# A float32 transformer stack on one core: the buffers of the weights' low parts moved by 128 bytes

### Which function is being tuned?

```python
def conv_glu(h, w_up, conv_w, conv_b, w_down):
    gate, val = jnp.split(h @ w_up, 2, axis=-1)
    return (jax.nn.silu(dwconv3(gate, conv_w, conv_b)) * val) @ w_down

def swiglu(h, w_gate, w_up, w_down):
    return (jax.nn.silu(h @ w_gate) * (h @ w_up)) @ w_down
...
for l in range(DEPTH):
    h = rmsnorm(x, ffn1_norm[l])
    x = x + 0.5 * swiglu(h, ffn1_w_gate[l], ffn1_w_up[l], ffn1_w_down[l])
    ...
```

### What does the change do?

A pad of 128 bytes per partition (32 words) is put ahead of the ring `w_lo`, and the pad behind it shrinks from 192 bytes to 64. So the four `w_lo` buffers lie 128 bytes further on, and all that is declared behind them stays where it was. A buffer of `w_hi` or `w_lo` is 4,096 bytes long, so that within a ring all buffers have the same address modulo 256. Before, `h` and `act` lie at -64 from `w_hi` and at -64 from `w_lo` (modulo 256); after, at -64 from `w_hi` and at +64 from `w_lo`.

```diff
         raw_lo = [sb(f"raw_lo{n}", [P, 2, D], F32R) for n in range(RAW)]
         w_hi = [sb(f"w_hi{n}", [P, D], F32R) for n in range(RING)]
+        sb("place_lo", [P, 32])
         w_lo = [sb(f"w_lo{n}", [P, D], F32R) for n in range(RING)]
-        sb("place_h", [P, 48])
+        sb("place_h", [P, 16])
         res = [sb("res_x", [P, KD, T]), sb("res_c", [P, KD, T])]
         h_hi = sb("h_hi", [P, KD, T], F32R)
         h_lo = sb("h_lo", [P, KD, T], F32R)
```

### What did one profiled run look like?

The page is one execution under the profiler, slowest core; times in us unless marked ns, Lnnn a source line. Parts: engine busy times, 40 slices in busy tenths (PEclk is TensorE's granted clock), DMA queues, the critical chain, the costliest instruction groups (busy, mean ns, idle before and its releaser), DMA issues.

```text
span 2837.9 us, 51179 instructions
## 1 busy us (share of the span) xinstructions
PE 2604.1 (92%) x20292; PEld 2445.1 (86%) x20292; DVE 1853.1 (65%) x2857; ACT 1415.0 (50%) x2226; POOL 345.5 (12%) x416
## 2 busy tenths in 40 slices
PE   5789998999999887789999888899999988889999
PEld 3575678998999887689999878899999987889999
DVE  6896656766756598867666555666666665566664
ACT  6465655746646644357554433355445443334543
POOL 2340001010010176610000101100000010110000
PEclk8998998999999999999999988999999998899999
DMA  7474413555554322135655422165555542226454
GB/s 297 181 252 171 144 50 120 191 194 177 191 182 158 121 89 75 60 127 199 208 184 187 163 82 90 52 222 172 182 202 192 193 163 80 77 75 221 165 187 139
DMA packets 114372, 441.16 MB, mean 155 GB/s; under 512 B 6832, under 2 KB 7856, under 8 KB 113712
## 3 DMA queue, kind: packets, MB, share of 16 engines
q1 hardware_dynamic: 114224, 439.15, 45.1%
HBM read 438.07 MB, written 1.05 MB: 155 GB/s over the span
## 4 chain that ended last, share of the span: by engine, by line
PE 79%; DVE 13%; ACT 3%; issue 2%; DMA 2%; POOL 0%; SPq 0%; DVEq 0%; ACTq 0%; POOLq 0%
PE bank L455 22%; PE bank L456 22%; PE bank L457 22%; PE bank L1114 2%; DVE w_lo L446 2%; PE bank L1627 2%; PE bank L1129 2%; DMA raw<-in_ada 1%; DVE rstd L1085 1%; DVE raw_lo L537 1%; PE bank L1116 1%; PE bank L1619 1%; PE bank L1137 1%; ACT w_hi L437 1%; DVE hg_w L1463 1%
## 5 line engine op out<-in xcount | busy, mean ns | idle before, releaser
L446 DVE TENSOR_TENSOR w_lo<-raw,w_hi 128x1024 fp32r<-128x1024 f32 (+1 forms) x730 | 886.2, 1223 | 429.3 <-ACT w_hi L437 428.3
L455 PE MATMUL bank<-h_hi,w_hi 128*128 128x256 f32 x3744 | 1076.7, 288 | 45.0 <-DVE h_lo L686 24.6
L456 PE MATMUL bank<-h_lo,w_hi 128*128 128x256 f32 x3744 | 1055.2, 282 | 0.0
L457 PE MATMUL bank<-h_hi,w_lo 128*128 128x256 f32 x3744 | 1054.2, 282 | 0.0
L437 ACT ACTIVATE w_hi<-raw 128x1024 fp32r<-128x1024 f32 (+1 forms) x730 | 753.3, 1038 | 465.8 <-PE bank L457 464.5
L455 PEld LDWEIGHTS bank<-h_hi,w_hi 128*128 128x128 f32 x3744 | 720.2, 192 | 58.6 <-issue 38.9
L456 PEld LDWEIGHTS bank<-h_lo,w_hi 128*128 128x128 f32 x3744 | 719.3, 192 | 0.9
L457 PEld LDWEIGHTS bank<-h_hi,w_lo 128*128 128x128 f32 x3744 | 716.7, 191 | 0.0
L455 PE MATMUL bank<-act_hi,w_hi 128*128 128x256 f32 x1232 | 343.6, 279 | 0.0
L456 PE MATMUL bank<-act_lo,w_hi 128*128 128x256 f32 x1232 | 343.6, 279 | 0.0
L457 PE MATMUL bank<-act_hi,w_lo 128*128 128x256 f32 x1232 | 343.5, 279 | 0.0
(11 more groups left out here) (270 smaller groups left out, 3752.9 us busy)
## 6 DMA issues: line engine op xcount, KB each, us to landing
raw<-in_b_up SPq DMA_DIRECT2D x88, 1024.0 KB, 4.9
raw<-in_up SPq DMA_DIRECT2D x66, 1024.0 KB, 4.9
raw<-in_ada SPq DMA_DIRECT2D x48, 1024.0 KB, 5.0
raw<-in_b_down SPq DMA_DIRECT2D x48, 1024.0 KB, 4.9
raw<-in_down SPq DMA_DIRECT2D x36, 1024.0 KB, 4.9
raw<-in_hg_x SPq DMA_DIRECT2D x16, 1024.0 KB, 4.9
raw<-in_b_gla SPq DMA_DIRECT2D x16, 1024.0 KB, 4.8
raw<-in_b_ga SPq DMA_DIRECT2D x16, 1024.0 KB, 4.9
```

What stands on the lines that cost most here:

```text
L446: dve.tensor_tensor(w_lo[k % RING][:, 0:width], raw[p % RAW][:, place, 0:width], w_hi[k % RING][:, 0:width], ALU.subtract).then_inc(lo_rea ...
L455: pe.matmul(out_ap, a_hi, b_hi, start=start, stop=False)
L456: pe.matmul(out_ap, a_hi, b_lo, start=False, stop=False)
L457: return pe.matmul(out_ap, a_lo, b_hi, start=False, stop=stop)
```

### What were the times without the change?

| | before |
|---|---|
| time, median of 3 runs | 2827.79 us (2825.46 to 2837.35) |
| the profiled execution: time, span | 2839.67 us, 2837.9 us |
| mean granted clock of TensorE | 0.949 |
| PE (matmuls) busy | 2604.1 us, 92% |
| PEld (weight loads) busy | 2445.1 us, 86% |
| DVE (VectorE) busy | 1853.1 us, 65% |
| ACT (ScalarE) busy | 1415.0 us, 50% |
| chain that ended last | PE 79%, DVE 13%, ACT 3%, issue 2%, DMA 2% |

### What did the forecast say?

The prediction took TensorE to bound the kernel where the change acts. It bounded the effect at 22 us either way, expected most of that not to appear, and forecast 2,825 us, range 2,794 to 2,852.

### What happened to the run time?

The kernel now needs 0.83% less time.

| | before | after |
|---|---|---|
| time, median of 5 runs each | 2830.77 us (2825.46 to 2837.35) | 2808.13 us (2806.80 to 2808.94) |
| ratio, with 95% interval | | 0.9917 (0.9899 to 0.9936) |
| the profiled execution: span | 2837.9 us | 2807.1 us |
| mean granted clock of TensorE | 0.949 | 0.951 |
| PE busy | 2604.1 us, 92% | 2571.5 us, 92% |

A forecast was written before the change was run, and what follows sets the result against it.

The forecast's parts named there:

- most likely no change: Whole kernel: a time within 0.5% of before, chance 0.52; faster by over 0.5% had 0.28.
- TensorE bounds the kernel in these stages: Linear layers: runs of triples, each matmul under the next weight load, clock at 1.00, nothing waited for.
- no instruction comes or goes: The change adds and removes no instruction; only the four w_lo buffers move, by 128 bytes.
- VectorE would not matter: VectorE's 730 subtractions, 886.2 us beside TensorE's work: a somewhat shorter or longer one is mostly hidden.
- the pace is not one number at the full clock: Full stretches of TensorE: 112.8 ns a matmul in one, 117.2 ns late in the kernel.
- this bound of 22 us: Loads of w_lo: 4.4 ns each times 3,744 + 1,232, 0.8% in either direction, most expected not to appear.
- the matmul with w_lo is no slower than its neighbours in the triple: Triples of 288, 282 and 282 ns differ little, so no cost was seen that the move takes away.
- +64 might be the worse distance: Slower case: every matmul beside a w_lo load loses 4.4 ns, 2,850 us; slower by over 0.5% had chance 0.20.

### Why the prediction missed the gain

The main cause of the outcome: in the kernel before, each feed-forward stage runs at one of two paces of TensorE, 113.3 or 117.8 ns a matmul, and keeps it to its end; four of seven were at the long pace in the profiled execution. With w_lo moved by 128 bytes none of the seven was. The same feed-forward stage took 182.79 us before and 175.89 us after, 6.9 us less; four such stages are 27.6 us of the 30.8 us between the profiled executions, and 22.6 us between the medians is 3.3 of them. The rest of the 30.8 us, about 3 us, lies in the mixing parts of the second block (attention and recurrence, between its feed-forward layers), which in each of its two layers took 335.1 us before and 333.5 after; its cause is open.

The forecast was 2825 us and most likely no change; measured were 2808 us, inside its range but not by its reasoning.

- That TensorE bounds the kernel in these stages, and that no instruction comes or goes, held. That VectorE would not matter held too: its 730 subtractions took 886.2 us before and 885.7 after.
- That the pace is not one number at the full clock, 4.4 ns apart in two stretches, was read rightly, and it was the thing that the change moved. Its use as a bound was wrong in what it multiplied: it was put on the loads of w_lo in all stages, 4,976 times 4.4 ns or 22 us. In fact all matmuls of a triple pay, but only in the long stages. That this bound of 22 us comes so near to the 22.6 us measured, and that the range held with it, is luck.
- The step that failed: the matmul with w_lo is no slower than its neighbours in the triple, so the move takes no cost away. The three kinds were equal in a long stage because the whole pipeline runs at one pace; equality within the triple does not say that none of its operands sets the pace. The comparison that would have told was stage against stage: the feed-forward layers on the tokens and on the context run the same code, and their stretches had 532 and 512 matmuls at the same clock and the same share of transfers. So did a 4% loss show itself in the trace of before, in four stages, without a cause in the code.
- That +64 might be the worse distance was half right. With h and act at +64 from both parts of the weights the kernel took 2864 us, 1.3% longer than before, with six of seven stages long; at +64 from the high and -64 from the low parts 2854 us, four stages at 118.9 ns. Of the layouts traced only that of the change, h and act at -64 from w_hi and at +64 from w_lo, had no long stage.

Shown is what the long pace does not need: with loads and splits cut to 8 columns of 1024, three of seven stages were still long in the layout of before, and seven of seven in the layout in which the low parts of h and act were moved instead, in one execution each. So the long pace arises with little but TensorE's own streams and weight loads on those buffers; that these two hold each other up is argued from this, not shown. Shown is also that the place counts and not the mere fact of a move: moving w_lo and all behind it by 256 bytes left the time where it was (ratio 1.0002, interval 0.9976 to 1.0028), while each of the four layouts with a move by 128 bytes changed it, by -0.8% to +1.5%. That all hangs on places modulo 256 fits this, but no other multiple was tried.

Open is the rule. Moving w_lo by 128 bytes gave no long stage, moving h_lo and act_lo by 128 bytes gave seven, 2868 us, although by the starts in the trace every stream then has the same distance from the load beside it. What draws the pace at the start of a stage is open as well: it is drawn in the layout of before, and with h and act at +64 from w_hi and -64 from w_lo too, where three stages were short and four long. No reads of single addresses are in the trace, and no finer step was tried.

The Trainium skill, "TensorE: Matmul & The Clock Gate", section "Step-by-step: what each phase is for", says that loading the next tile's weights does not steal read bandwidth from the running matmul. These runs sit badly with it: with the same instructions, clock and overlap, the places of the operands alone made 113.3, 117.8 or 118.9 ns a matmul, though no trace shows which read waited. The Trainium skill, "SBUF — State Buffer", section "SBUF: two separate sides", says that transfers cannot slow a compute operation; here the runs agree, since at 2 GB/s instead of 190 both paces stayed.

### What carries over to other kernels?

When the same loop runs at two paces in one trace at one granted clock, count the matmuls in equal stretches of each of its stages: a mean over the kernel, or a comparison of the matmuls inside one group, hides it. A move of one of TensorE's two operands by 128 bytes was worth 4% of a stage here, and a scatter of runs that is several times one stage's loss (2816 to 2848 us, 6.9 us a stage) can be a sign of it. Time the few placements and take the fastest; the sign of the distance alone foretold nothing here, and runs that agree with each other can all be long (2866 to 2871 us with the low parts of h and act moved).

### What did the runs show of the hardware that was not expected?

A pace, once taken in a feed-forward stage, outlasts the semaphore waits at the slabs and the change from the up to the down projection, and changes only between stages: in all seven stages before and after, every sixth of a stage, past its first 60 matmuls, has the same 113.3 or 117.8 ns.

One mean can hide different patterns. In a long stage of before the three distances from start to start in a triple are nearly equal, 117.5 to 118.3 ns. With h_lo and act_lo moved the mean is the same 117.8, made of 116.2, 119.6 and 117.5; with h and act at +64 from w_hi and at -64 from w_lo it is 118.9, made of 117.5, 121.2 and 117.9. In both the longest follows the start of the matmul of w_hi with the low part, the one beside the load of w_lo. With loads and splits cut as well, two of the seven stages of the layout with h_lo and act_lo moved split the same mean as 118.3, 117.9 and 117.1.

Where the roles are exchanged, so that the weights stream past loaded activations, the change did nothing. The stretches below lie in the same layer, each 16 us, in this order: of the kernel before, of the kernel after, of the layout with h_lo and act_lo moved, and of the layout with h and act at +64 from both parts of the weights (the number to read is the count behind the first time, TensorE's matmuls; the granted clock is 1.00 in all four). With 138 matmuls the first two are at the long pace; with 143 and 144 the others are at the short one. In the third it is h_lo that is loaded, so there, and in the feed-forward stages of the kernel after, where w_lo is loaded, a step of 128 bytes in the loaded operand goes with the short pace.

```profile
867.00:883.00 16.00, 16.00 (x138) 16.00 (x138) 7.08 (x6) 7.45 (x12) 0.00 (x0) 1.00 0.38 132
```

```profile
860.00:876.00 16.00, 16.00 (x138) 16.00 (x137) 7.08 (x6) 7.62 (x12) 0.00 (x0) 1.00 0.40 132
```

```profile
875.00:891.00 16.00, 16.00 (x143) 16.00 (x142) 7.08 (x6) 7.68 (x12) 0.00 (x0) 1.00 0.38 132
```

```profile
868.00:884.00 16.00, 16.00 (x144) 16.00 (x143) 6.97 (x6) 7.66 (x12) 0.00 (x0) 1.00 0.39 132
```

It is no rule: the fourth has no step at all and the short pace, and with h and act at +64 from w_hi and at -64 from w_lo the loaded operand of the feed-forward stages makes the step as well, and four of these ran at 118.9 ns.
